# Filler products on TensorE at the router and between two layers, and six banks for turned tokens

**Profiler page.** One profiled execution on the slowest core, in us unless ns is written; L12 is line 12 of the kernel. 1 busy time (PEld: TensorE's weight loads), 2 busy tenths in 40 slices (PEclk: granted clock), 3 DMA queues, 4 the chain that ended last, 5 costly groups with the idle time before them and its releaser, 6 DMA issues.

```text
span 1835.9 us, 34037 instructions
## 1 busy us (share of the span) xinstructions
PE 1552.0 (85%) x15310; PEld 1188.3 (65%) x15310; DVE 759.5 (41%) x1531; ACT 597.0 (33%) x1061; POOL 76.3 (4%) x85
## 2 busy tenths in 40 slices
PE   8999999999999999976666666899999966676665
PEld 8989998998899897542333232799896533233332
DVE  7886678886555655111011010546664101010111
ACT  5765546665455653000000000546642000000001
POOL 1020000000110001000000000001010000000000
PEclk9999999999999999998877878899999988877787
DMA  6534446554473568999999999844488999999997
GB/s 260 184 142 151 172 172 243 193 185 161 161 275 127 195 265 359 390 428 431 429 430 430 430 429 431 344 166 147 185 353 342 429 429 430 429 430 431 430 429 307
DMA packets 45680, 566.91 MB, mean 309 GB/s; under 512 B 6640, under 2 KB 7184, under 8 KB 10336
## 3 DMA queue, kind: packets, MB, share of 16 engines
q1 hardware_dynamic: 40176, 552.62, 73.6%
q0 software_dynamic: 3584, 11.51, 1.7%
q10 hardware_dynamic: 1776, 0.62, 0.1%
HBM read 563.66 MB, written 1.05 MB: 308 GB/s over the span
## 4 chain that ended last, share of the span: by engine, by line
PE 63%; DMA 32%; another core or an unknown queue 2%; DVE 2%; ACT 1%; issue 0%; SPq 0%; DVEq 0%; ACTq 0%
DMA slab<-in_slabs 31%; PE bank L569 14%; PE bank L570 14%; PE bank L571 14%; PE bank L1075 6%; PE bank L1118 2%; PE bank L1134 1%; PE bank L539 1%; PE bank L901 1%; PE bank L960 1%; PE bank L924 1%; PE bank L1052 1%; PE bank L581 0%; PE bank L589 0%; PE bank L585 0%
## 5 line engine op out<-in xcount | busy, mean ns | idle before, releaser
L1075 PE MATMUL bank<-slab,xe 128*32 128x256 f32 x4096 | 315.9, 464 | 160.1 <-DMA slab<-in_slabs 158.8
L1156 DVE TENSOR_TENSOR wl<-slab,wh 128x1024 fp32r<-128x1024 f32 (+1 forms) x286 | 348.2, 1231 | 190.2 <-ACT wh L1790 189.8
L569 PE MATMUL bank<-hth,wh 128*128 128x256 f32 x1344 | 387.1, 288 | 0.1
L570 PE MATMUL bank<-htl,wh 128*128 128x256 f32 x1344 | 380.0, 283 | 0.0
L571 PE MATMUL bank<-hth,wl 128*128 128x256 f32 x1344 | 379.9, 283 | 0.0
L1790 ACT ACTIVATE wh<-slab 128x1024 fp32r<-128x1024 f32 (+1 forms) x286 | 296.2, 1045 | 166.0 <-PE bank L571 158.2
L1075 PEld LDWEIGHTS bank<-slab,xe 128*32 128x32 f32 x4096 | 143.7, 129 | 311.4 <-DMA slab<-in_slabs 198.4
L569 PEld LDWEIGHTS bank<-hth,wh 128*128 128x128 f32 x1344 | 257.3, 191 | 9.7 <-issue 7.8
L570 PEld LDWEIGHTS bank<-htl,wh 128*128 128x128 f32 x1344 | 257.5, 192 | 0.1
L571 PEld LDWEIGHTS bank<-hth,wl 128*128 128x128 f32 x1344 | 257.3, 191 | 0.0
L1118 PE MATMUL bank<-slab,ha 128*32 128x256 f32 x2048 | 142.1, 426 | 70.1 <-DMA slab<-in_slabs 68.7
(11 more groups left out here) (376 smaller groups left out, 2190.8 us busy)
## 6 DMA issues: line engine op xcount, KB each, us to landing
slab<-in_slabs SPq DMA_DIRECT2D x251, 2048.0 KB, 48.0
slab<-in_slabs SPq DMA_DIRECT2D x23, 1024.0 KB, 11.0
bias<-in_bias POOLq DMA_DIRECT2D x32, 192.0 KB, 3.3
bias<-in_bias POOLq DMA_DIRECT2D x8, 256.0 KB, 5.8
x<-in_x SPq DMA_DIRECT2D x2, 512.0 KB, 4.3
rg<-in_rg POOLq DMA_DIRECT2D x1, 1024.0 KB, 8.9
bt<-in_rel POOLq DMA_DIRECT2D x1, 768.0 KB, 10.3
fg<-in_final_g POOLq DMA_DIRECT2D x1, 512.0 KB, 3.7
```

The lines of the kernel that those rows point to most:

```text
L569: e.matmul(o, wh, xh, start=start, stop=False, skip_group_check=True)
L570: e.matmul(o, wh, xl, start=False, stop=False, skip_group_check=True)
L1075: t = e.matmul(bk[bank][32 * j:32 * j + 32, 0:256], XE[:, c, :], w[:, k, 256 * j:256 * j + 256], start=(c == 0), stop=(c == 7))
L1156: e.tensor_tensor(lo, src, hi.bitcast(F32), ALU.subtract).then_inc(*dve_l.mark(p))
```

**Timings so far.**

| | us |
|---|---|
| median of three runs (lowest, highest) | 1834.25 (1833.59, 1835.57) |
| the profiled execution's own time | 1837.73 |
| its span in the profile | 1835.9 |
| TensorE (PE) busy | 1552.0 (85%) |
| VectorE (DVE) busy | 759.5 (41%) |
| ScalarE (ACT) busy | 597.0 (33%) |
| TensorE idle before the experts' up products, for slabs | 158.8 |
| TensorE idle before the experts' down products, for slabs | 68.7 |
| mean granted clock of TensorE | 0.923 |

**Computes.**

```python
def second_block(x, ...):
    h = x
    for l in range(DEPTH_2):                     # 2 layers
        h = h + hybrid_mixer(rmsnorm_2(h, norm_mix[l]), ...)
        h = h + expert_choice_ffn(rmsnorm_2(h, norm_ffn[l]), w_router[l], w_expert_gate[l],
                                  w_expert_up[l], w_expert_down[l])
    return rmsnorm_2(h, norm_final)

def rmsnorm_2(x, g):
    xf = x.astype(jnp.float32)
    y = xf * lax.rsqrt(jnp.mean(xf * xf, axis=-1, keepdims=True) + RMS_EPS)
    return (y * g.astype(jnp.float32)).astype(x.dtype)

def expert_choice_ffn(h, w_router, w_gate, w_up, w_down):
    B, S, D = h.shape
    cap = CAPACITY_FACTOR * S // N_EXPERTS       # 32
    aff = jax.nn.softmax(jnp.einsum('bsd,de->bse', h, w_router).astype(jnp.float32), axis=-1)
    gate, idx = lax.top_k(jnp.swapaxes(aff, 1, 2), cap)
    bidx = jnp.arange(B)[:, None, None]
    xe = h[bidx, idx]
    a = jnp.einsum('becd,edf->becf', xe, w_gate)
    u = jnp.einsum('becd,edf->becf', xe, w_up)
    ye = jnp.einsum('becf,efd->becd', jax.nn.silu(a) * u, w_down)
    return jnp.zeros_like(h).at[bidx, idx].add(gate[..., None].astype(h.dtype) * ye)
```

**Patch.**

`warm(b, n)` places n filler products into bank b without a wait for another engine's step. It is called at the router (one ahead of the wait for the mask, three ahead of the gather, two ahead of the turn, two ahead of the first expert's products, in both layers), in the first layer's last expert (two and five ahead of its two last half slabs, two ahead of the wait for `ye`), and in the norm "m1" (six ahead of the sums, four ahead of transpose 5). The `keep` of "m1" gets a second wait with two products. The eight turned tokens of "m1" go through banks 7, 0, 1, 3, 2, 4 in turn, not through four banks. Bank 4 is copied out earlier for that, and the first group of the second layer's queries and keys moves to bank 1.

```diff
--- before.py
+++ after.py
@@ -458,6 +458,7 @@
     rotate(groups)
     for l in range(2):
         rot.update({("va", l, tb): 4 + tb for tb in range(2)})
+        rot.update({("qka", 1, 0): 1})
         rot.update({("mg", l, n): (0, 1, 3, 2)[n % 4] for n in range(8)})
 
     sched_f = schedule(8, 32, "ffstfwv", lambda s: 3 * (s + 1))
@@ -520,7 +521,7 @@
 
     def turned_at(tag, c):
 
-        return (7, 0, 1, 3)[c % 4] if tag == "m1" else c
+        return (7, 0, 1, 3, 2, 4)[c % 6] if tag == "m1" else c
 
     def tensor_program(e):
         P = Eng(e)
@@ -538,17 +539,26 @@
                 for _ in range(n):
                     e.matmul(bk[b][:, 0:128], ident[:, :], ident[:, :], start=True, stop=True)
 
+        def warm(b, n):
+
+            bank_free(b)
+            for _ in range(n):
+                e.matmul(bk[b][:, 0:128], ident[:, :], ident[:, :], start=True, stop=True)
+
         def norm(tag):
             if tag == "m0":
                 keep([(act_s, ("sq0", tag)), (dve_s, ("s2", tag, 0)), (dve_s, ("s2", tag, 1))], 4, 3)
             elif tag == "m1":
-                keep([(dve_s, ("sq", tag, 1))], 2, 3)
+                warm(2, 6)
+                keep([(dve_s, ("sq", tag, 1)), (dve_s, ("rs", tag, 0))], 2, 3)
             else:
                 keep([(act_s, ("sq0", tag)), (dve_s, ("sq1", tag))], 4, 3)
             if tag != "m1":
                 keep([(dve_s, ("rs", tag, 0)), (dve_s, ("rs", tag, 1))], 2, 3)
             for c in range(8):
                 b = turned_at(tag, c)
+                if tag == "m1" and c == 5:
+                    warm(b, 4)
                 bank_free(b)
                 for tb in range(2):
                     P.wait_ge(*(dve_s if tb else act_s)["xn", tag, c // 4])
@@ -1035,6 +1045,7 @@
             t.then_inc(*pe_s.mark(("turned", l)))
             reader[6] = [(dve_s, ("mask", l))]
             P.wait_ge(*s_io["tri"])
+            warm(4, 1)
             P.wait_ge(*dve_s["mask", l])
             bank_free(5)
             e.matmul(bk[5][:, 0:16], TRI, MT[:, 0:16], start=True, stop=True)
@@ -1087,8 +1098,11 @@
                 t.then_inc(*pe_s.mark(("gt", l, ex)))
 
             back_order = [(0, 0), (0, 2), (1, 1), (1, 3), (0, 1), (0, 3), (1, 0), (1, 2)]
+            warm(4, 3)
             pick_tokens(0)
+            warm(4, 2)
             turn_tokens(0)
+            warm(4, 2)
             for ex in range(16):
                 expert_up(ex, "eg", 0)
                 reader[0] = [(dve_s, ("ea", l, ex))]
@@ -1107,6 +1121,8 @@
                     turn_tokens(ex + 1)
                 for i in range(2):
                     for n, key, k0, nk in parts("ed", l, ex, i):
+                        if l == 0 and type(key) is tuple:
+                            warm(2, 5 if key[1] else 2)
                         P.wait_ge(*s_slab[slot[n]][n])
                         P.wait_ge(*act_s["gz", l, ex])
                         P.wait_ge(*act_s["ha", l, ex])
@@ -1124,6 +1140,8 @@
                         bank_free(b)
                         e.matmul(bk[b][:, :], ident[:, :], X[:, (b - 4) // 2, b % 2 * 512:b % 2 * 512 + 512], start=True,
                                  stop=False, skip_group_check=True)
+                if (l, ex) == (0, 15):
+                    warm(2, 2)
                 P.wait_ge(*dve_s["ye", l, ex])
                 for m, (tb, j) in enumerate(back_order):
                     b, rows_ = 4 + 2 * tb + j // 2, slice(32 * j, 32 * j + 32)
@@ -1178,6 +1196,9 @@
                 s = slice(512 * h, 512 * h + 512)
                 x = bk[6][:, :] if tag == "m1" and h == 0 else X[:, 1, s]
                 e.tensor_scalar(XN[:, 1, s], x, c_rs[:, 5:6], None, ALU.mult).then_inc(*dve_s.mark(("xn", tag, h)))
+            if tag == "m1":
+                V.wait_ge(*act_s["xn", tag, 0])
+                e.tensor_copy(X[:, 0, 0:512], bk[4][:, :]).then_inc(*dve_s.mark(("xc", 0, 0)))
             for p in ahead[0:1]:
                 low(p)
             for c in range(8):
@@ -1657,7 +1678,7 @@
             else:
                 bank_squares("m1", XNs["m1"][:, 1, 512:1024])
                 norm("m1", range(N1 + NL, N1 + NL + 3))
-                for b in range(3):
+                for b in range(1, 3):
                     e.tensor_copy(X[:, b // 2, b % 2 * 512:b % 2 * 512 + 512], bk[4 + b][:, :]).then_inc(*dve_s.mark(("xc", 0, b)))
             for p in range(first[f"qka{l}", 0], first[f"vb{l}", 0]):
                 split(p)
```

**Effect.** The kernel needs nearly the same time, 0.21% less.

| | before | changed |
|---|---|---|
| median, us | 1834.51 | 1830.67 |
| lowest to highest of 12 runs, us | 1832.37 to 1837.03 | 1829.28 to 1832.95 |
| the profiled execution's own time, us | 1837.73 | 1829.40 |
| its span, us | 1835.9 | 1827.6 |

The ratio is 0.9979, with a 95% interval of 0.9972 to 0.9986: faster by 3.8 us (2.6 to 5.1), about half of the 7.5 us forecast; 1830.67 us lies near the slow end of the range given. The two profiled executions differ by more, by 8.3 us: the one of before was slower than its kernel's usual run, the one of after faster.

The account below looks back on a forecast made before the run. TensorE's clock and the weight stream together were taken to bound the kernel where the change acts. Routers 3.8 us plus between the layers 4.2, less 0.5, gave 7.5 us: 1834.25 to 1826.8 us, range 1822.5 to 1831.5.

Parts of the forecast that it names:

- the fillers would hold the clock up: At both routers and between the layers: filler products in TensorE's waits keep the granted clock from falling to half.
- the stream would open 1.9 us earlier at each router: Each router: gather saves 0.8 us, first expert's part 0.85, turned tokens 0.25; 3.8 us for two.
- the earlier start would be kept to the end: Behind each router: TensorE's chain delays a weight stream that bounds everything behind it, so the 1.9 us saved counts.
- the part between the layers would win 4.2 us: Between the layers: write-back 1.1 us, turned tokens 0.9, first pieces 2.2; kept because the mixer behind is TensorE's own work.
- The write-back: End of the first layer: 2.56 us becomes about 1.5 us, 1.1 us saved.
- The turned tokens: Norm between the layers: 1.17 us bank wait goes, their 1.97 us shrinks; 0.9 us counted beside ScalarE's chain.
- The first dense pieces: Behind the norm between the layers: the first pieces' 5 us at half clock save 2.2 us.
- the fillers would cost 0.5 us: At all filler places: fillers ending late cost about 0.5 us in all, taken off the 8.0 us gain.
- The opposite outcome that the forecast named: Clock falls anyway, fillers end late: 1.5 us between layers, 1 us at each router; 1837.5 us, chance of slower 0.03.

**Why the prediction was right in its mechanism and twice too large in its size.**

**The main cause.** The kernel got 3.8 us faster (1834.51 to 1830.67 us, ratio 0.9979, interval 0.9972 to 0.9986) because filler products put into TensorE's waits keep it at full clock, with a granted clock of 1.00 where it was 0.50. By the traces, the short chain behind each router ends 1.5 to 1.6 us earlier, so that the weight stream, which had run dry, opens that much earlier in each layer; between the layers 2.3 us are won, 0.8 of them by the six banks. 7.5 us were forecast. Of the 3.7 us that are missing, 1.9 are one term: the gain between the layers was taken from one execution of the kernel before in which the half clock lasted about 17 us, longer than in any of the four other profiles without fillers there.

The stages, as means over eight profiles of five kernels (five without fillers at the routers, three with; four without fillers between the layers and with four banks, three with fillers and six banks; the "stream" rows run from the issue to the last expert's last up slab):

| stage | without, us | with, us | gain | forecast |
|---|---|---|---|---|
| first router, turned logits to the stream's issue | 16.0 (15.7 to 16.6) | 14.55 | 1.5 | 1.9 |
| second router, the same | 16.1 (15.4 to 16.5) | 14.55 | 1.6 | 1.9 |
| between the layers | 28.7 (27.5 to 30.6) | 26.4 (26.0 to 27.2) | 2.3 | 4.2 |
| first layer's stream behind the issue | 405.1 (404.8 to 405.4) | 405.3 (405.0 to 405.5) | -0.1 | 0 |
| second layer's stream behind the issue | 406.1 (405.5 to 406.7) | 406.7 (406.3 to 407.2) | -0.6 | 0 |
| lateness of the fillers | | | none seen | -0.5 |

The stages add up to about 4.7 us, inside the interval of what was measured (2.6 to 5.1 us). Against the forecast, 1.9 us are missing between the layers, 0.7 at the routers and 0.7 behind them, and the 0.5 us set aside for late fillers come back. The remaining 0.9 us lie within the interval.

**That the fillers would hold the clock up: right.** In the five profiles without fillers at the routers the granted clock was 0.50 (1.2 GHz) ahead of and in expert 0, in both layers; in the three with them it was 1.00 (2.4 GHz) there every time. Before the fall TensorE had been busy for 1.17 of 2 us and had waited 0.83 us at most at a time; with the fillers it was busy for 2.00 of those 2 us. These are figures of the first layer's router in the first profile of each kernel.

**That the stream would open 1.9 us earlier at each router: the size was a little off.** It opened 1.5 and 1.6 us earlier. The forecast charged the whole gather with half clock, as in the second layer of the one trace (1.83 us against 1.05). In the first layer of that same trace the gather took 1.27 us, since the clock fell in the middle of it.

**That the earlier start would be kept to the end: right for the first layer, open for the second.** Behind the first router the stream takes 405.1 us without and 405.3 us with fillers. Behind the second the mean is 0.6 us longer with them, but the single values overlap (405.5 to 406.7, 406.3 to 407.2), so that this may be scatter.

**That the part between the layers would win 4.2 us: the step that failed.** It won 2.3 us. The sum had three terms, all taken from one execution whose clock was at half from the write-back to the dense pieces, for about 17 us on end. The write-back, 2.56 us at half clock, was to win 1.1 us: it won next to nothing, because in both repeats of the kernel before, and in the kernel with the router's fillers alone, it already took 1.52 us (with the banks alone it took 2.56). Up to the first turned token, that is with the last expert's products and the write-back, the stretch took 16.5 us in the mean of the four profiles with neither fillers nor banks there (17.9 us with the banks alone, where the clock was at half) and 16.6 us with the whole part. The turned tokens were to win 0.9 us: they won 0.8 us, all of it by the banks. With the banks alone and the clock at half, that step was as short (4.01 us against 4.80) as in the changed kernel. The first dense pieces were to win 2.2 us: they won 1.6 us (5.83 us, against 7.80, 6.62, 7.33 and 7.81), or 1.2 us if the profile with the banks alone is counted too. There they took 5.82 us without any filler, since the half clock had come early and ended ahead of them. Worked out from these traces, as the time beyond 16.04 us up to the first turned token and 5.83 us for the dense pieces, an execution without fillers there lost about 0.8, 1.5, 1.8, 2.0 and, in the one that the forecast used, 3.9 us; the three with fillers lost 0.1, 0.2 and 1.4 us. With the whole part between the layers alone the kernel took 1832.98 us, ratio 0.9994 (0.9985 to 1.0003), at most 2.8 us faster.

**What would have told it.** The profiled execution of the kernel before took 1837.73 us, 3.5 us above the median of its three runs and 2.2 above the highest. Of the 33 us from 1140 to 1173 us, 20.5 were at half clock; in the two repeats it was 11.4 and 13.7 us. The forecast took its durations from that execution and subtracted them from the median. The Trainium skill says in "TensorE: Matmul & The Clock Gate", section "Part 1: The HAM clock gate (the "warmup" mystery)", that the window in which activity is watched isn't tied to the kernel's start, so that the point at which the clock rises behind the first products varies from run to run. The traces agree, and show it for falls in the middle of the kernel too: in the five profiles without fillers between the layers, the clock fell 10.0 to 15.9 us after the stretch began, and the same 182 instructions of the same kernel took 27.51, 28.17 and 30.55 us.

**That the fillers would cost 0.5 us: not seen.** At the second router they left 0.07 us of the wait of 0.83 us ahead of the gather and 0.23 us of the 0.67 us ahead of the first expert's products, and the work behind them started as soon after its input as before. Between the layers, in the two profiles at full clock throughout the last expert's down products, the first turned token started 0.1 to 0.2 us later than at its earliest without fillers (16.13 and 16.24 us against 16.04), which may be the stream's scatter. The opposite outcome that the forecast named, a clock that falls all the same with fillers that then end late, didn't occur. (Its parts, 1.5 us and twice 1 us, would have given 1837.75 us, not 1837.5.) In one profile the clock was still at half in the last expert's products just ahead of its first filler; it was back at 1.00 at 1149.0 us and that filler started at 1149.36, so the fillers held the clock and did not raise it.

**What stays open.** The routers' fillers alone gave 1.6 us (0 to 3.1), the rest alone 1.1 us (-0.6 to 2.8). Their sum, 2.7 us, is below the 3.8 us of the whole, but the intervals allow them to add up, and none of these runs shows that they help each other. How the gain splits is known from the stages of the traces only, so it isn't shown by whole times that the routers bring more than the rest, and the fillers between the layers were not run apart from the banks. The end of the kernel, which the change doesn't touch, took 21.1 to 21.6 us behind the last up slab in seven profiles and 23.0 us in the one with the routers' fillers alone, where the clock was at half.

**What to carry to other kernels.**

Fillers pay where a short chain of TensorE's work, broken by waits on other engines, holds up a stream that has run dry or dense work of TensorE's own; put them right ahead of the wait and make them no longer than the wait. A duration at half clock, in one trace, is one draw: before it goes into a sum, hold the profiled execution's own time against the median, and where it is several microseconds off, take the sum from the stretches that also show in a second profile, or shrink it. A gain of a few microseconds, put together from stretches of 1 to 2 us, needs several profiles of both kernels, since one pair showed 8.3 us here where the medians moved by 3.8.

**What the runs showed of the hardware that was not expected.**

The clock of TensorE fell at the routers with no idle time longer than 1.0 us in the 10 us ahead of it; in the first profile the engine was busy for 1.17 us of the last 2. There it fell in five executions of five without fillers, 10.2 to 12.7 us behind the router's turned logits. Between the layers, behind a long stretch of products that wait for slabs, the fall that reaches the norm came 10.0 to 15.9 us after the stretch's start. Once the clock had fallen it also came back without fillers, and when it did decided which products paid: the write-back, the first dense pieces, or both. The slab stream itself is steady to 0.2% in the first layer, 404.8 to 405.5 us from the issue behind the router to the last expert's last up slab, and to 0.4% in the second, 405.5 to 407.2 us, over eight executions and five different kernels.
